# A decoder block's prologue: load order, split weight waits, and eight gates in another stage

**Trace summary.** The page is one execution under the profiler, slowest core; times in us unless marked ns, Lnnn a source line. Parts: engine busy times, 40 slices in busy tenths (PEclk is TensorE's granted clock), DMA queues, the critical chain, the costliest instruction groups (busy, mean ns, idle before and its releaser), DMA issues.

```text
span 1635.3 us, 25071 instructions; the slowest of 8 cores (1631.3 to 1635.3 us)
## 1 busy us (share of the span) xinstructions
PE 1551.5 (95%) x7772; PEld 718.5 (44%) x7928; DVE 699.6 (43%) x1113; ACT 547.0 (33%) x1334; POOL 555.7 (34%) x688
## 2 busy tenths in 40 slices
PE   3578999999999999999999999999999999999998
PEld 2333444444444444444444444444444444444443
DVE  4446575758585857635304124033042231330321
ACT  3445454545454545424203113022031130220320
POOL 2556686867676756421020020110200201102001
PEclk9889999999999999999999999999999999999999
DMA  8494496757575745477522021120220111301101
GB/s 183 95 176 104 123 175 121 189 128 170 127 183 109 176 97 136 119 223 223 158 78 52 27 90 14 52 77 1 77 52 18 74 40 39 91 1 55 49 1 65
DMA packets 103009, 162.23 MB, mean 99 GB/s; under 512 B 64096, under 2 KB 64096, under 8 KB 101856
## 3 DMA queue, kind: packets, MB, share of 16 engines
q1 hardware_dynamic: 100128, 132.81, 27.8%
q0 software_dynamic: 2752, 27.79, 11.5%
HBM read 125.45 MB, written 65.01 MB: 116 GB/s over the span
## 4 chain that ended last, share of the span: by engine, by line
PE 86%; DVE 4%; issue 3%; POOL 2%; DMA 2%; ACT 2%; DVEq 0%; SPq 0%; POOLq 0%; ACTq 0%
PE ps L694 13%; PE pb L589 12%; PE pa L715 7%; PE pt L694 7%; PE pv L694 7%; PE pb L715 7%; PE pa L714 6%; PE pa L604 6%; PE pb L714 6%; PE pb L497 2%; PE pa L618 2%; PE pa L619 2%; DMA xin<-x 2%; PE ps L526 2%; PE pb L498 1%
## 5 line engine op out<-in xcount | busy, mean ns | idle before, releaser
L1159 POOL TENSOR_SCALAR stats<-stats 128x1 f32<-128x1 f32 x127 | 30.2, 238 | 805.1 <-ACT tmp L891 690.5
L1130 DVE TENSOR_TENSOR act<-rl 128x512 bf16<-128x512 f32 x256 | 190.0, 747 | 220.2 <-ACT rl L876 219.3
L589 PE MATMUL pb<-hT,wmix 128*128 128x512 bf16 x989 | 235.9, 380 | 3.8 <-issue 1.7
L694 PE MATMUL ps<-h2T,wup 128*128 128x512 bf16 x1001 | 229.9, 379 | 1.2
L715 PE MATMUL pa<-wdn,act 128*128 128x512 bf16 x512 | 194.2, 379 | 1.1
L714 PE MATMUL pa<-wdn,act 128*128 128x512 bf16 x491 | 186.1, 379 | 0.0
L715 PE MATMUL pb<-wdn,act 128*128 128x512 bf16 x480 | 182.1, 379 | 0.9
L714 PE MATMUL pb<-wdn,act 128*128 128x512 bf16 x462 | 175.2, 379 | 0.0
L694 PEld LDWEIGHTS ps<-h2T,wup 128*128 128x128 bf16 x1024 | 100.2, 98 | 120.8
L589 PEld LDWEIGHTS pb<-hT,wmix 128*128 128x128 bf16 x1024 | 93.1, 98 | 106.5 <-issue 12.1
L876 ACT ACTIVATE rl<-ps 128x512 f32<-128x512 f32 x128 | 76.4, 597 | 138.9 <-PE ps L694 135.5
(11 more groups left out here) (177 smaller groups left out, 2221.7 us busy)
## 6 DMA issues: line engine op xcount, KB each, us to landing
xres<-x SPq DMA_DIRECT2D x34, 512.0 KB, 4.7
xb<-x_d SPq DMA_DIRECT2D x32, 512.0 KB, 3.5
y<-xb SPq DMA_DIRECT2D x31, 512.0 KB, 2.6
xin<-x SPq DMA_DIRECT2D x30, 512.0 KB, 5.1
x_d<-xres SPq DMA_DIRECT2D x30, 512.0 KB, 4.3
h_d<-h2b SPq DMA_DIRECT2D x32, 256.0 KB, 2.5
s_wup<-w_up POOLq DMA_DIRECT2D x16, 512.0 KB, 6.9
s_wdn<-w_down POOLq DMA_DIRECT2D x16, 512.0 KB, 6.8
```

Of the source, the lines that this page charges most:

```text
L589: m = pe.matmul(bank[2 + i], lhsT=wmix[:, fo, c0:c0 + 128], rhs=hT[:, t % 3, k, :], start=k == 0, stop=k == 7)
L694: m = pe.matmul(bank[4 + j % 4], lhsT=wup[:, j, k, :], rhs=h2T[:, t % 2, k, :], start=k == 0, stop=k == 7)
L1130: ve.tensor_tensor(out=act[:, j, :], in0=r, in1=r, op=ALU.mult).then_inc(*inc("act", t, j))
```

**Starting point.**

| of the kernel before | |
|---|---|
| time, median of 3 runs | 1636.18 us (1634.06 to 1844.22) |
| the profiled execution's own time | 1636.34 us |
| its span, slowest core (all cores) | 1635.3 us (1631.3 to 1635.3) |
| mean granted TensorE clock, die 0 and die 1 | 0.989, 0.991 |
| TensorE busy (PE) | 1551.5 us, 95% |
| VectorE busy (DVE) | 699.6 us, 43% |
| ScalarE busy (ACT) | 547.0 us, 33% |
| GpSimd busy (POOL) | 555.7 us, 34% |

**Reference program.**

```python
def reference(x, g_mix_pre, w_in, b_in, w_pool, pool_scale, attn_sinks, w_branch_pool,
              w_branch_attn, w_out, g_mix_post, g_mlp_pre, w_up, w_down, g_mlp_post):
    # DEPTH = 1; D_MODEL = 1024, D_FF = 4096, 8 query heads, 2 kv heads of 64, window 128
    h = _rmsnorm(x, g_mix_pre)
    proj = h @ w_in + b_in
    u_pool, q, k, v, gates = jnp.split(proj, IN_SPLITS, axis=-1)   # 512, 512, 128, 128, 2048
    y_pool = _multiscale_pool(u_pool, w_pool, pool_scale)          # windows 2, 4, 8, 16
    q, k = _partial_rotary(q, cos, sin), _partial_rotary(k, cos, sin)
    y_attn = _sliding_window_sink_attention(q, k, v, attn_sinks)   # blocks of 128
    g = jax.nn.sigmoid(gates)
    g_pool, g_attn = g[..., :D_MODEL], g[..., D_MODEL:]
    merged = g_pool * (y_pool @ w_branch_pool) + g_attn * (y_attn @ w_branch_attn)
    x = x + _rmsnorm(merged @ w_out, g_mix_post)
    h2 = _rmsnorm(x, g_mlp_pre)
    ff = jnp.square(jax.nn.relu(h2 @ w_up)) @ w_down
    return x + _rmsnorm(ff, g_mlp_post)
```

**Modification.** Loads: all four blocks of x of tile 0 go ahead of the constants on SyncE; the load of `w_qkv` is issued once x block 2 of tile 0 has landed, in two halves with a semaphore each, and `w_u` after it; the first two groups of `w_mix` are issued in the prologue instead of in stage -1. Prologue: four transposes of h in a row, then qkv of blocks 0 and 1 over the first half of the weights, then over the second half, then blocks 2 and 3; the blocks use three pairs of PSUM banks in turn. A small Exp on ScalarE is placed ahead of the first evictions of q and k. Stage -1: each step also computes one gate of tile 0 (groups 0 to 3) and keeps the result in SBUF ranges that are idle then; the scores use one pair of banks where they alternated between two. Stage 0: each step computes one gate (groups 4 to 7) instead of two, and `fuse` runs one step ahead in bank 2 or 3. Stages 1 to 7 and the MLP phase are as before.

```diff
+
+
+    zone_h = zone_mix + 49152
+    gate_out = at("gate_out", [128, 2, 2, 512], F32, zone_h + 24576)
+    gate_h = at("gate_h", [128, 2, 2, 512], F32, zone_h + 16384)
+    gate_h2b = at("gate_h2b", [128, 2, 512], F32, zone_x + 8192)
+    gate_res = at("gate_res", [128, 2, 512], F32, zone_x + 4096)
...
+    def gate_of(t, fo, i):
+
+        if t > 0:
+            return gt[:, fo % 2, i, :]
+        if fo < 2:
+            return gate_out[:, fo, i, :]
+        if fo < 4:
+            return gate_h[:, fo - 2, i, :]
+        if fo < 6:
+            return gt[:, fo - 4, i, :]
+        return (gate_h2b, gate_res)[fo - 6][:, i, :]
+
+    def gate_bank(t, fo, i):
+
+        if t > 0:
+            return 2 + i
+        return i if fo < 4 else 2 + i
+
+    def qkv_bank(n, b):
+        return (2, 0, 4, 2)[b] if n == 0 else 2
...
             if in_xin(t, b):
                 sp.wait_ge(*ge("h", LAST, b))
+            elif t == 0 and b == 1:
+                sp.wait_ge(*ge("merged", 0, 7))
...
         load_x(0, 0)
         const(gpre[:], g_mix_pre.partition_broadcast(128), "c_gpre")
         load_x(0, 1)
-        const(sink8[:], attn_sinks.partition_broadcast(128), "c_sink")
-        const(bqkv[:], b_qkv.partition_broadcast(128), "c_qkv")
         load_x(0, 2)
         load_x(0, 3)
-        const(bug[:], b_ug, "c_small", "bug")
+        const(bqkv[:], b_qkv.partition_broadcast(128), "c_qkv")
+        const(bug[:], b_ug, "c_bug")
+        const(sink8[:], attn_sinks.partition_broadcast(128), "c_sink")
         const(pscale[:], pool_scale, "c_small", "pscale")
+        load_x(1, 0)
+        load_x(1, 1)
         const(wpoolf, w_pool, "c_small")
-        for b in range(4):
-            load_x(1, b)
+        load_x(1, 2)
+        load_x(1, 3)
         for b in range(2):
             load_x(2, b)
-        for b in range(2):
-            load_res(0, b)
+        load_res(0, 0)
         const(gpost[:], g_mix_post.partition_broadcast(128), "c_gains", "post")
         const(gpre2[:], g_mlp_pre.partition_broadcast(128), "c_gains")
         for t in range(-1, NT):
@@ -385,9 +411,15 @@
                 if t + 2 < NT:
                     norm_out(t + 2, 3)
             if t == 0:
-                for b in range(4):
+                norm_out(2, 0)
+                norm_out(2, 1)
+                sp.wait_ge(*ge("merged", 0, 3))
+                norm_back(2, 0)
+                norm_back(2, 1)
+                for b in (2, 3):
                     norm_out(2, b)
                     norm_back(2, b)
+                load_res(0, 1)
...
-        def qkv(n, b):
-            take(2, "qkvp", n, b, 2)
-            take(3, "qkvp", n, b, 2)
...
+        def qkv(n, b, ks=range(8)):
+            f = qkv_bank(n, b)
+            if ks[0] == 0:
+                take(f, "qkvp", n, b, 2)
+                take(f + 1, "qkvp", n, b, 2)
+                pe.wait_ge(*(ge("hTc", n, b) if n < 2 else ge("ht%d" % (n % 3 * 4 + b), n, b)))
+            for k in ks:
...
+                pe.matmul(bank[f], lhsT=lhsT, rhs=wqkv[:, k, 0:512], start=k == 0, stop=k == 7)
+                m = pe.matmul(bank[f + 1][:, 0:256], lhsT=lhsT, rhs=wqkv[:, k, 512:768], start=k == 0, stop=k == 7)
+            if ks[-1] == 7:
+                m.then_inc(*inc("qkv_mm", n, b))
...
-            take(0, "fused", fo)
+            f = 2 + fo % 2
+            take(f, "fused", fo)
             if fo == 0:
                 pe.wait_ge(*ge("c_dve", "wpool"))
+            pe.wait_ge(*ge("w_mix%d" % fo))
...
         def scores(a, hs):
...
-            take(f, "ex", a, hs, 3)
-            take(f + 1, "ex", a, hs, 3)
-            s = scores_of(a, hs)
+            take(4, "ex", a, hs, 3)
+            take(5, "ex", a, hs, 3)
+            s = ps
...
         def gate(t, fo, i):
             name = ("gp", "ga")[i]
-            take(2 + i, name, t, fo)
+            f = gate_bank(t, fo, i)
+            take(f, name, t, fo)
             if t == 0 and i == 0:
                 pe.wait_ge(*ge("w_mix%d" % fo))
...
-                pe.wait_ge(*ge("w_out", 4))
+                pe.wait_ge(*ge("w_out", 0))
...
         pe.wait_ge(*ge("c_dve", "ident"))
-        h_transposes(0, 0)
-        h_transposes(0, 1)
-        qkv(0, 0)
-        qkv(0, 1)
+        for b in range(4):
+            h_transposes(0, b)
+        pe.wait_ge(*ge("w_qkv0"))
+        for b in range(2):
+            qkv(0, b, range(4))
+        pe.wait_ge(*ge("w_qkv1"))
+        for b in range(2):
+            qkv(0, b, range(4, 8))
+        qkv(0, 2)
         qk_transposes(0, 0)
+        qkv(0, 3)
         scores(0, 0)
-        h_transposes(0, 2)
         qk_transposes(0, 1)
-        scores(0, 1)
-        qkv(0, 2)
-        h_transposes(0, 3)
-        qkv(0, 3)
+        pool_in(0, 0)
+        pool_in(0, 1)
         qk_transposes(0, 2)
-        for c in range(4):
-            pool_in(0, c)
+        pool_in(0, 2)
+        pool_in(0, 3)
         qk_transposes(0, 3)
         for t in range(-1, NT):
             a, n = t + 1, t + 2
             for fo in range(8):
-                if 0 < a < NT:
+                if 0 < a < NT or a == 0 and fo > 0:
                     scores(a, fo)
+                if t > 0:
+                    gate(t, fo, 0)
                 if t < 0 and fo > 0:
                     prob_transposes(0, fo - 1)
+                if t < 0:
+                    if fo % 2 == 0:
+                        h_transposes(1, fo // 2)
+                    else:
+                        qkv(1, fo // 2)
+                    gate(0, fo // 2, fo % 2)
+                if t == 0:
+                    gate(0, 4 + fo // 2, fo % 2)
                     if fo < 7:
-                        scores(0, fo + 1)
-                if t >= 0:
-                    gate(t, fo, 0)
-                    if t == 0:
-                        fuse(fo)
-                if t < 0 and fo % 2 == 0:
-                    h_transposes(1, fo // 2)
-                elif t < 0:
-                    qkv(1, fo // 2)
+                        fuse(fo + 1)
                 if 0 < a < NT and fo == 0:
                     qk_transposes(a, 3)
                 if 0 < a < NT and fo > 0:
                     prob_transposes(a, fo - 1)
+                if t > 0:
+                    gate(t, fo, 1)
                 if t >= 0:
-                    gate(t, fo, 1)
...
                         qk_transposes(n, b - 1)
                     pool_in(n, b)
...
-            if fo >= 2:
+            if t == 0:
+                if (fo, i) == (0, 0):
+                    sc.wait_ge(*ge("c_dve", "consts"))
+                if (fo, i) == (4, 0):
+                    sc.wait_ge(*ge("c_dve", "wpool"))
+                if (fo, i) == (7, 0):
+                    sc.wait_ge(*ge("h", 1, 3))
+            elif fo >= 2:
                 sc.wait_ge(*ge("merged", t, fo - 2))
             elif t == LAST:
                 sc.wait_ge(*ge("merged", t - 1, 6 + fo))
             elif t > 0:
                 sc.wait_ge(*ge("x1", t - 1, 2 + fo))
-            sc.activation(out=gt[:, fo % 2, i, :], in_=bank[2 + i], func=AF.Tanh, scale=0.5,
+            sc.activation(out=gate_of(t, fo, i), in_=bank[gate_bank(t, fo, i)], func=AF.Tanh, scale=0.5,
                           bias=bug[:, 4 + i * 8 + fo:5 + i * 8 + fo]).then_inc(*inc(name, t, fo))
         def exps(a, hs):
...
         pre_square(0, 1)
+        table("sint", sint)
         copy_hT(0, 0)
+        pre_square(0, 2)
         copy_hT(0, 1)
-        pre_square(0, 2)
-        qk_evict(0, 0)
+        table("cost", cost)
         pre_square(0, 3)
         copy_hT(0, 2)
+        copy_hT(0, 3)
+        sc.wait_ge(*ge("c_pool", "mhalf"))
+        sc.activation(out=warm[:], in_=mhalf[:], func=AF.Exp).then_inc(*inc("c_act", "warm"))
+        qk_evict(0, 0)
         qk_evict(0, 1)
         exps(0, 0)
-        copy_hT(0, 3)
+        sc.wait_ge(*ge("c_dve", "consts"))
+        pool_in(0, 0)
+        pool_in(0, 1)
+        qk_evict(0, 2)
         pre_square(1, 0)
-        qk_evict(0, 2)
-        sc.wait_ge(*ge("c_dve", "consts"))
-        for c in range(4):
-            pool_in(0, c)
+        pool_in(0, 2)
+        pool_in(0, 3)
         qk_evict(0, 3)
         for t in range(-1, NT):
             a, n = t + 1, t + 2
@@ -828,22 +885,26 @@
                     exps(0, fo)
                 if t < 0 and fo % 2 == 0:
                     copy_hT(1, fo // 2)
+                if t < 0:
+                    gate(0, fo // 2, fo % 2)
+                if t < 0 and fo in (2, 4, 6):
+                    qk_evict(1, fo // 2 - 1)
+                if t < 0 and fo in EARLY_SQUARES:
+                    pre_square(*EARLY_SQUARES[fo])
                 if 0 < a < NT and fo == 0:
                     exps(a, 0)
                     qk_evict(a, 3)
-                if t < 0 and fo in EARLY_NORMS:
-                    pre_square(*EARLY_NORMS[fo])
                 if t == 0 and fo in SQUARES_2:
                     pre_square(2, SQUARES_2[fo])
-                if t == 0:
-                    fuse(fo)
```

(97 more changed lines are left out.)

21 lines of the change are left out of this document (7 added, 14 removed).

**Outcome.** The kernel now needs 1.0% less time.

The changed kernel takes 1618.64 us (median of 4 runs, 1617.82 to 1621.45) against 1636.14 us before (median of 4): 17.5 us less, a ratio of 0.990 with a 95% interval of 0.9881 to 0.992. The prediction was 1623 us. The profiled execution took 1617.82 us; its slowest core has a span of 1616.8 us and its eight cores lie between 1608.3 and 1616.8 us, where those of the kernel before lay between 1631.3 and 1635.3 us. (Of all runs a few took over 1660 us with one die at a lower clock; they are left out of the comparisons.)

A forecast was written before the change was run, and what follows sets the result against it. TensorE was taken as the limit in stage 0, but as waiting on the attention chain in stage -1. Terms of 4 + 10 - 1 = 13 us won gave 1623 us, with 1611 to 1635 in 8 of 10 cases.

The forecast's parts named there:

- Stage 0, forecast 10 us won: In stage 0, eight gates leave TensorE (13.8 us); exchanges between engines show again, so 10 us won, stage about 48 us.
- Stage -1, forecast 1 us lost: In stage -1, 13.8 us of gates enter 22.8 us of idle TensorE; longer steps and better clock nearly cancel, 1 us lost.
- the attention chain: In stage -1, TensorE is busy 34.3 of 57.1 us, waiting on attention work through VectorE, ScalarE and GpSimd.
- The clock, forecast to rise: In stage -1, denser work should keep the mean granted clock higher than 0.76; no size given for the rise.
- The prologue, forecast 4 us won: In the prologue, transposes and qkv lose a 6.2 us wait; late weights keep the first product near 25 us; 4 us won.
- The strongest way to the other side: Late weights cost the prologue 8 us, stage -1 grows 13.8 us, stage 0 gives back 10: 1648 us; slower had chance 0.02.

**Why the prediction was right in the total and wrong in its parts.**

The time fell by 17.5 us, from 1636.1 to 1618.6, where 13 us and a range of 1611 to 1635 us had been given. The direction and the range held. That it came near is partly luck: in stage -1 two errors nearly cancel, a gain of 7.1 us that was not seen and a price of 5.6 us that was taken for 1.

**The main cause of the outcome.** Three parts of nearly equal size make the 17.5 us, as a chain of kernels shows, each taken against the kernel before of its own runs. (1) With only the norms of tile 1 in stage -1 made one step after their square sums, the kernel is 5.2 us faster than before. (2) With the new order of loads and the new prologue as well, but all gates of tile 0 still in stage 0, it is 11.5 us faster, 6.3 more; the prologue then ends at 48.2 us, 5.8 earlier than with the norms alone. (3) With eight of the gates moved from stage 0 into stage -1 it is 17.5 us faster, 6.0 more. The second step also holds the single pair of score banks, the early loads of `w_mix` and the small Exp, and the third the earlier `fuse` and the later load of half of `w_out`; none of these was tried alone. On the median core the gates are worth more, 8.2 us (a span of 1612.9 us against 1621.1); on the slowest, which is the metric, part of it is lost.

**Stage 0, forecast 10 us won, a stage of 48 us: right in mechanism, slightly low.** The eight steps took 58.5 us before and 46.7 after on the median core, 11.8 us less. It was said that VectorE and GpSimd, with 35 us each, would make the exchanges between engines show again. On three cores they do not: there the steps take 44.6 to 44.8 us, and all of the gates' 13.8 us comes out of the stage. Core 3 before, then core 3 and core 6 of the changed kernel:

```profile
114.78:173.25 58.47, 52.31 (x318) 23.21 (x318) 35.80 (x70) 32.36 (x104) 35.05 (x33) 1.00 0.54 115
103.65:148.27 44.62, 38.40 (x249) 17.34 (x250) 35.96 (x67) 27.16 (x95) 34.21 (x33) 1.00 0.47 115
104.43:153.56 49.13, 40.10 (x244) 18.19 (x249) 35.56 (x67) 27.24 (x95) 34.08 (x33) 0.93 0.50 110
```

What the other five cores lose goes with one wait, of TensorE for the exponentials that empty its score banks (core 3, then core 6):

```profile
137.52 0.39 PE L586 MATMUL ps<-kT,qT 64*128 64x256 bf16 x4 [1.92 <-ACT prob L814]
141.31 0.61 PE L586 MATMUL ps<-kT,qT 64*128 64x256 bf16 x4 [4.92 <-ACT prob L814]
```

The three fast cores stand 1.9 to 2.1 us there and keep a granted clock of 1.00; the five others stand 3.1 to 4.9 us, their clock over the steps is 0.93 to 0.96, and they take 46.6 to 49.1 us. On core 6 the clock was 0.50 for the 3.7 us behind the wait. Ahead of these exponentials ScalarE stood on a load of x, as the last section tells.

**Stage -1, forecast 1 us lost: this is the step that failed.** The length that was taken for the stage without gates was wrong, and so was their price. It was said that the gates would go into TensorE's idle time at next to no cost, with the better clock nearly paying for longer steps. The stage's length, 59.0 to 57.5 us, seems to bear that out, and doesn't. With the gates taken out again the stage took 51.9 us, so the gates cost 5.6 us; and the stage had become 7.1 us shorter by something that the prediction never mentions. Most of it is the norm: making the norms one step later, on the kernel before, took 5.9 us off this stage. The 1.2 us that are left stay open. In the kernel before, ScalarE issued a block's square sum behind the exponentials of the same step, GpSimd made its root, and VectorE stood on that norm with the next row maximum behind it, 16.8 us in all in three waits, of which the longest, 11.0 us, began in the prologue. In the changed kernel VectorE reaches the norm one step later. With that part alone the stage took 53.1 us instead of 59.0 and the three waits 4.9 us. The description of the change does not name this step; the diff has it as the table `EARLY_SQUARES` and a few moved lines, and the trace of the kernel before shows its price as the idle time of VectorE ahead of `htok`. The prediction called the stage limited by "the attention chain" and did not ask which wait in that chain was part of attention at all.

**The clock, forecast to rise: right.** In stage -1 the granted clock was 0.77 before and 0.92 after, as a mean of the eight cores; with the gates put back it was 0.83, and with the later norms alone 0.81. A pair of qkv products (512 and 256 columns) shows both levels in one stage of the changed kernel (TensorE's timeline, core 2):

```profile
68.26 0.63 PE L529 MATMUL pb<-wqkv,hT 128*128 128x512 bf16 x1
68.68 0.42 PE L530 MATMUL pb<-wqkv,hT 128*128 128x256 bf16 x1
68.90 0.63 PE L529 MATMUL pb<-wqkv,hT 128*128 128x512 bf16 x1
...
81.97 0.38 PE L529 MATMUL pb<-wqkv,hT 128*128 128x512 bf16 x1
82.19 0.27 PE L530 MATMUL pb<-wqkv,hT 128*128 128x256 bf16 x1
82.29 0.38 PE L529 MATMUL pb<-wqkv,hT 128*128 128x512 bf16 x1
```

From one 512-column product to the next it is 0.64 us at 68 us and 0.32 us at 82 us. The granted clock of the two stretches is 0.50 and 1.00, which is 1.2 and 2.4 GHz. The Trainium skill, "TensorE: Matmul & The Clock Gate", section "Wait — 56ns, not 53.3ns?", gives starts 426.7 ns apart for 512 columns at the lower level and 215.7 ns at the higher; the rows agree, with 0.42 us from the start at 68.26 to the one at 68.68, and 0.22 us from 81.97 to 82.19.

**The prologue, forecast 4 us won: right in direction, too small.** The first product starts where it did (24.6 and 24.3 us), and the second half of the weights is not there before 27 us (28.3 us at the earliest), both as was said. What was mis-sized is what follows: the prologue ended at 48.2 us instead of 55.1, 6.9 us earlier. The prediction counted the 6.2 us wait for the second normalized block as gone. It is not gone (2.8 to 5.6 us on the eight cores), and it lies ahead of the first product; behind the transposes seven of the eight cores still wait for weights. On the slowest core the chain that ended last runs there through the load of x block 2 (9.5 us) and then through the second half of the weights (18.8 us, until 32 us). The gain is behind the first product: between it and the end of the prologue TensorE was idle 7.3 us before and 3.1 after, and busy 22.9 and 21.7 us (medians of eight cores). All four blocks are transposed by then, where the kernel before still had blocks 2 and 3 to transpose between the products and waited for its one bank pair to be emptied (1.6 and 1.9 us). What the three bank pairs and the small Exp are worth by themselves was not tried; with the Exp, a table load of 1.28 us that stood ahead of the first exponentials (at 38.2 us) stands ahead of the first evictions (at 24.7 us). The gain depends on x being early: with the old order of loads under the new order of compute the fourth block was transposed at 36.0 us instead of 22.6 and the kernel took 1628.2 us; with the new loads under the old compute it took 1640.6 us, more than before. With both halves of the weights awaited together the prologue ended 4.8 us later and the kernel took 2.5 us more. The Trainium skill, "DMA: Bandwidth & Descriptors", section "Issuing engines are not separate DMA queues", says that DMAs issued by different engines run on the same 16 DMA engines and interleave. By that rule the weights issued on GpSimd hold up x issued on SyncE; the runs agree: x blocks 2 and 3 landed 26.5 us after their issue with the weights issued beside them, and 10 us after it with the weights held back (and the constants behind x); with one more group of weights issued early beside them, 32 us after it.

**The strongest way to the other side**, 1648 us by late weights and a stage -1 longer by all 13.8 us, did not come. The first product was not late, and of the 13.8 us of gates 5.6 showed in the stage.

**What to carry to other kernels.**

When a stage is bound by a chain through several engines, take the waits inside it one by one and ask whether each belongs to the chain: a side task whose input is made in the same step (here a norm behind its own square sum) stalls the chain on an in-order engine, and here one step of distance took 16.8 us of such waits down to 4.9 and the stage down by 5.9. Work moved into idle time of TensorE is not free in a stage of short exchanges: 13.8 us cost 5.6 there and saved 12.5 elsewhere, and as the slowest core counts, the kernel kept 5.5 to 6.0 of it. An order of loads and an order of compute are one design; each half of this one, tried alone, made the prologue 3 to 4 us longer.

**What the runs showed that was not expected.**

The cores part. Before, the eight spans lay within 4.0 us; after, within 8.5 us, and the metric is the slowest. The prologue ends between 46.5 and 52.0 us, as the weights land, and stage 0's steps take 44.6 to 44.8 us on three cores and 49.1 on the worst, at a clock of 1.00 and 0.93. On the slowest core the chain in stage 0 goes through a load (start us, us, what):

```profile
131.84 10.22 DMA xin<-x
142.78 0.39 issue
143.35 1.40 ACT prob L814 x8
```

The load of an x block for tile 2 took 10.2 us. It was issued 1.6 us after the half of w_out that the change moved into this stage (that load started at 130.2 us), and ScalarE, with the block's square sum ahead of the next exponentials, stood still for 5.4 us. All eight cores bear this out: the slowest of these x blocks and the half of w_out take the same time on each to 0.2 us (8.5 to 8.8 us on the three fast cores, 9.7 to 11.6 on the others); the stage's other x blocks took 3.5 to 5.2 us on the three slowest cores of this stage and on core 2. With the gates put back, and this half of w_out loaded ahead of stage 0 as before, no x block of the stage took over 5.9 us on any core, the steps took 59.1 to 59.3 us on all of them, and the spans lay within 2.3 us. But that kernel differs in the gates too, and no run moved the w_out load alone, so what another place for it would win is not shown.
